# Small level products and dense projection products in turn, in the HGRN levels of a decoder step

## What was changed

In each level the 8 small products and the first 7 dense products of the quarter alternate one to one, small first and small last; the sample product of levels 0 and 1 and the semaphore follow the eighth small product, and the remaining 11 dense products come after that. The number and the kinds of instructions stay the same on every engine. The wait for the weights of job j+1, which stood between the small and the dense products of level 3, now stands ahead of that level's first small product.

```diff
@@ hgrn_head on PE, in the loop over levels @@
+                    job, s, b0, part, steps = (j, n0 % 2, 0, l + 1, hT_) if l < 3 else (j + 1, (n0 + 1) % 2, 3, l - 3, hT_)
+                    if part == 0:
+                        pe.wait_ge(w_lo, job + 1)
                     for i in range(NPT):
                         qv = Q[:, P * i:P * i + P].rearrange("p (b z w) -> p b z w", z=2, w=w)[:, :, 1, :]
                         ins = mmul(ps[:, 6 + l % 2, 64 * i:64 * i + 64].rearrange("p (b w) -> p b w", w=w),
                                    K[:, P * i:P * i + P], qv, start=True, stop=True)
+                        if i < NPT - 1:
+                            feat_mm(s, b0, 18 * part + i)
                     if l < 2:
...
                     ins.then_inc(inc, 1)
-                    if l < 3:
-                        feat(j, n0 % 2, 0, hT_, (l + 1, 4))
-                    else:
-                        feat(j + 1, (n0 + 1) % 2, 3, hT_, (l - 3, 4))
+                    for m in range(18 * part + NPT - 1, 18 * part + 18):
+                        ins = feat_mm(s, b0, m)
+                    if part == 3:
+                        ins.then_inc(steps.sem, 1)
+                        used(job)
```

## The computation

```
f    = lb + (1 - lb) * sigmoid(z);  logf = log(f)
kf   = (1 - lb) * sigmoid(-z)
cum  = cumsum(logf)                      # inside a chunk
att[t, s] = sum_c q[t, c] * k[s, c] * exp(cum[t, c] - cum[s, c])   for s <= t
o    = att @ v + (q * exp(cum)) @ state
```

## Baseline

| | |
|---|---|
| Median of 3 runs | 3099.82 us (3081.87 to 3109.3) |
| Profiled execution, its own time | 3079.84 us |
| Span of its trace | 3078.0 us |
| PE busy | 2868.6 us, 93% of the span |
| Weight loads busy | 2580.0 us, 84% |
| DVE, ACT, POOL busy | 1295.8, 653.5, 641.9 us |
| Mean granted TensorE clock | 0.948 of full |
| All of line 1553's products | 672 matmuls, from 235 to 737 us of the trace |

### Its profile

One profiled execution on the slowest core, in us unless ns is written; L12 is line 12 of the kernel. 1 busy time (PEld: TensorE's weight loads), 2 busy tenths in 40 slices (PEclk: granted clock), 3 DMA queues, 4 the chain that ended last, 5 costly groups with the idle time before them and its releaser, 6 DMA issues.

```text
span 3078.0 us, 41731 instructions
## 1 busy us (share of the span) xinstructions
PE 2868.6 (93%) x16482; PEld 2580.0 (84%) x16482; DVE 1295.8 (42%) x2031; ACT 653.5 (21%) x1068; POOL 641.9 (21%) x322
## 2 busy tenths in 40 slices
PE   5889999998899999999988898888789999999998
PEld 5779888897799999999977787767679999999997
DVE  4323444434544444444454334253454444444444
ACT  4311121211411111111123313241441111111110
POOL 5012332222421111221114001000142111112210
PEclk8889999998899999999998988888799999999999
DMA  4121011111121111111102121001012111111211
GB/s 156 28 62 43 23 41 49 50 36 29 42 55 41 41 41 41 41 51 51 55 21 62 35 62 28 15 14 45 12 38 56 46 41 41 41 41 46 56 28 57
DMA packets 186023, 135.34 MB, mean 44 GB/s; under 512 B 19616, under 2 KB 175456, under 8 KB 185888
## 3 DMA queue, kind: packets, MB, share of 16 engines
q1 hardware_dynamic: 181760, 129.69, 15.1%
q10 hardware_dynamic: 4160, 4.19, 0.4%
HBM read 124.61 MB, written 11.27 MB: 44 GB/s over the span
## 4 chain that ended last, share of the span: by engine, by line
PE 78%; PEld 9%; DVE 5%; issue 3%; ACT 2%; POOL 1%; PEldq 1%; DMA 1%; SPq 0%; DVEq 0%; ACTq 0%
PE ps L1245 41%; PE ps L1282 22%; PEld ps L1245 5%; PE ps L1434 3%; PEld ps L1553 2%; PE ps L1407 2%; PE ps L1419 2%; PE ps L1503 1%; PEld ps L1282 1%; POOL w_lo L488 1%; PEldq L1262 1%; PEld ps L1271 1%; DVE x L846 1%; PE ps L1459 1%; DVE normed_gained L843 1%
## 5 line engine op out<-in xcount | busy, mean ns | idle before, releaser
L843 DVE TENSOR_TENSOR x<-x,ps 128x512 f32<-128x512 f32 (+1 forms) x882 | 604.6, 686 | 913.1 <-PE ps L1282 891.7
L488 POOL TENSOR_TENSOR w_lo<-w_raw,w_hi 128x1024 fp32r<-128x1024 f32 x194 | 466.1, 2422 | 2172.7 <-ACT w_hi L484 2172.7
L1245 PE MATMUL ps<-hT_hi,w_hi 128*128 128x352 f32 x2976 | 719.9, 330 | 10.9 <-POOL w_lo L488 7.4
L1245 PE MATMUL ps<-hT_lo,w_hi 128*128 128x352 f32 x2976 | 711.0, 327 | 0.3
L1245 PE MATMUL ps<-hT_hi,w_lo 128*128 128x352 f32 x2976 | 708.4, 326 | 0.0
L1245 PEld LDWEIGHTS ps<-hT_hi,w_hi 128*128 128x128 f32 x2976 | 523.0, 192 | 39.9 <-POOL w_lo L488 7.7
L1245 PEld LDWEIGHTS ps<-hT_lo,w_hi 128*128 128x128 f32 x2976 | 524.9, 191 | 30.5 <-issue 2.7
L1245 PEld LDWEIGHTS ps<-hT_hi,w_lo 128*128 128x128 f32 x2976 | 524.3, 191 | 25.2
L1282 PE MATMUL ps<-w_hi,m_hi 128*128 128x512 f32 (+1 forms) x1060 | 429.6, 405 | 11.8 <-DVE m_lo L843 7.5
L1282 PE MATMUL ps<-w_lo,m_hi 128*128 128x512 f32 (+1 forms) x1060 | 425.6, 402 | 0.0
L1282 PE MATMUL ps<-w_hi,m_lo 128*128 128x512 f32 (+1 forms) x1060 | 423.6, 400 | 0.0
(11 more groups left out here) (225 smaller groups left out, 2379.9 us busy)
## 6 DMA issues: line engine op xcount, KB each, us to landing
w_raw<-in_w_ffn_in_dram SPq DMA_DIRECT2D x176, 256.0 KB, 3.2
w_raw<-in_w_ffn_out_dram SPq DMA_DIRECT2D x88, 256.0 KB, 3.7
w_raw<-in_w_in_hgrn_dram SPq DMA_DIRECT2D x52, 256.0 KB, 4.6
w_raw<-in_w_out_dram SPq DMA_DIRECT2D x32, 256.0 KB, 3.9
w_raw<-in_w_in_swa_dram SPq DMA_DIRECT2D x24, 256.0 KB, 3.8
x<-in_x_prompt_dram SPq DMA_DIRECT2D x8, 512.0 KB, 9.4
w_raw<-in_w_mem_kv_dram SPq DMA_DIRECT2D x16, 256.0 KB, 5.6
cache<-in_cache_mem_k_dram SPq DMA_DIRECT2D x4, 1024.0 KB, 7.3
```

What stands on the lines that cost most here:

```text
L488: nc.gpsimd.tensor_tensor(slot(1, s), raw[:, j3, :], slot(0, s).bitcast(F32), ALU.subtract).then_inc(w_lo, 1)
L843: return V_.tensor_tensor(out, a, b, op)
L1245: return mmul(ps[:, b0 + g, 0:TW], slot(a, s)[:, P * k:P * k + P], hT[b][:, k, TW * g:TW * g + TW], start=m < 3, stop=m >= 69)
```

## Forecast, written ahead of the run

PE was taken to bound the levels, so any wait in its order lengthens the kernel one for one. Waits of 1.6 us a head over six heads add 9.6 to the median 3099.8: 3109 us, range 3089 to 3128.

## On the chip

Run time stayed within half a per cent, up by 0.34%.

The changed kernel took 3103.84 us in the median of 19 executions (3097.29 to 3117.02), the kernel before 3094.83 in 19 beside them: a ratio of 1.0034 [1.0019, 1.0049], between 6 and 15 us. 3109 was predicted, on a median of 3099.8: 9.6 us more than before, where the two medians lie 9.0 apart. The profiled execution of the changed kernel has a span of 3101.0 us at a mean granted clock of 0.944; that of before had 3078.0 at 0.948.

What follows compares the result with a forecast made beforehand.

Steps and rivals of the forecast that it cites:

- Product costs: nothing: Mixing small and dense products on PE in 42 levels: forecast 0, with bounds of ±6 us.
- price for changing: Rival: each pair of changes between fp32 and fp32r costs 0.05 us, 15 us in all, 3124 us; chance 0.05.
- load that runs further ahead than one: Rival: loads use the port's idle 0.05 in 7 dense products a level, giving 3095 us; chance 0.08.
- The later release: Each level's semaphore to DVE and POOL rises 1.13 us later; PE waits 1.60 us a head, 9.6 in all.
- The spare: Time from DVE's query product's end to PE's next level, 0.68 to 1.51 us in head 1; wait is 1.29 less it.
- an uncovered load: After PE waits for DVE, the next level's first weight load is not hidden: 0.11 us, within the 0.16 added.
- The wait for `w_lo`, POOL, SP and ACT at nothing: Weight wait moved ahead of level 3, and work queued on other engines: no cost; POOL's split finished 17 us before.
- The clock: Rival: PE's new pauses lower the granted clock; 30 falls would give 3161 us; chance 0.04.

## Looking back

### Why the prediction was right

*Product costs: nothing.* Right. A trio takes 0.38 us in the mixed order; 252 pairs of changes are worth 0.40 us, and with the waits gone all 294 leave the levels 0.07 us from before. Both rivals that hang on this step fall: no price for changing (0.05 had been set), and no load that runs further ahead than one. The Trainium skill's reorder window ("TensorE: Matmul & The Clock Gate", Part 2: What happens when you issue a matmul), read as several loads ahead, is not borne out here: behind a dense product the small load starts 0.16 ahead of its matmul, after the start of that dense product, so one load is ahead and no more.

*The later release.* Right in mechanism and size: 1.60 us a head were forecast and the levels grew by 9.61 us in all, and PE's load starts 0.05 to 0.06 behind DVE's query product in levels 0, 1, 3, 4 and 5. The spare bears out on both sides: a release 0.49 later costs nothing, one 2.27 later (14 dense products) lengthens the levels by 56.5 us, 3.2 of it by two falls of the clock.

*Where it stood was a little off.* Levels 2 and 6 were to stay and grew by 0.12 and 0.11; level 0 was to be about 5.6 and was 5.50. The prediction put 0.11 for an uncovered load into the level that waits. A level is measured from its first matmul, and the trace has that start 2 ns behind its load's when PE has waited; the load then delays the second small product, inside the next level. So each 0.11 belongs one level later: out of level 0 and into 2, out of 3 and into 6; levels 1, 4 and 5 give one and take one. The sum is the same. DVE's copy starts 3.16 us into level 5 and not 3.05 for the same reason.

*The wait for `w_lo`, POOL, SP and ACT at nothing.* Right. Level 3 grew by 0.12, which is about the 0.22 set down for it less its uncovered load, now counted in level 4; nothing is left for `w_lo`.

*The clock.* Right that it stays at 1.00 in the levels; with pauses of 1.4 us it did fall there, twice. The time as a whole moved by the levels' 9.6 us within its interval, 6 to 15 us. That the medians lie 9.0 apart, so close to 9.6, is in part luck; the levels' +9.61 is what bears the forecast out.

### What to carry to other kernels

Where two engines pass work back and forth and a filler covers the way round, count the filler from the product that raises the semaphore to the wait, not its total: putting filler ahead of the release costs nothing until the spare is gone, and then one for one. Read that spare per stage, from the waited-for instruction's end to the waiter's start, before moving anything. And before an engine's instruction is moved to shorten a chain, look at what will then run beside it on the other engine: a 0.20 us DVE product beside a POOL split took 2.31.

### What the runs showed of the hardware

- A DVE product of two SBUF operands beside a POOL one: DVE 0.20 to 2.31 us, or 0.77 to 1.87; POOL 1.60 to 2.18. Which of the two is stretched differed: with the query product first, POOL began 0.04 to 0.05 ahead of DVE in levels 0 and 1 alike, and once it was POOL, once DVE; in levels 2 to 5 DVE began 0.04 ahead and it was POOL.
- The pace of small fp32 products with their loads: 0.111 us for 128 weight columns, 0.067 for 64, at the 2.4 GHz level.
- A gain in PE's work is not yet a gain in time: −8.06 us in the levels became −6 to +2, as the mean granted clock went from 0.9437 to 0.9415.
